# A hybrid attention and state-space layer in float32: fewer VectorE passes in the gated unit, a reciprocal moved to its last round, and search bits moved to other slots

**Profile.** One profiled execution on the slowest core, in us unless ns is written; L12 is line 12 of the kernel. 1 busy time (PEld: TensorE's weight loads), 2 busy tenths in 40 slices (PEclk: granted clock), 3 DMA queues, 4 the chain that ended last, 5 costly groups with the idle time before them and its releaser, 6 DMA issues. The chain is left out here.

```text
span 4212.3 us, 137314 instructions
## 1 busy us (share of the span) xinstructions
PE 3918.6 (93%) x60394; PEld 3198.2 (76%) x60394; DVE 2541.5 (60%) x5558; ACT 1646.6 (39%) x3548; POOL 299.3 (7%) x324
## 2 busy tenths in 40 slices
PE   4999999999999998999889799999998999596889
PEld 4888888898888887888768688888886666344754
DVE  5677777777777777767531544444543654876532
ACT  3444444444444444444321333322232233556531
POOL 3000120001200022000000000000000000000000
PEclk8999999999999999999999999999999999697999
DMA  2222222322232222222151333333332110100010
GB/s 73 83 80 82 78 63 82 88 75 80 63 87 82 80 71 69 79 79 79 36 154 46 90 95 96 96 98 100 95 90 65 34 31 16 47 1 1 1 56 35
DMA packets 525759, 290.02 MB, mean 69 GB/s; under 512 B 34544, under 2 KB 514016, under 8 KB 525216
## 3 DMA queue, kind: packets, MB, share of 16 engines
q1 hardware_dynamic: 525216, 281.90, 23.1%
HBM read 267.55 MB, written 12.58 MB: 67 GB/s over the span
## 5 line engine op out<-in xcount | busy, mean ns | idle before, releaser
L1340 PE MATMUL b_bank<-b_hR,b_wR 128*128 128x512 f32 x1024 | 399.2, 390 | 12.9 <-DVE b_wL L1345 12.9
L1340 PE MATMUL b_bank<-b_hL,b_wR 128*128 128x512 f32 x1024 | 398.9, 390 | 0.0
L1340 PE MATMUL b_bank<-b_hR,b_wL 128*128 128x512 f32 x1024 | 398.8, 389 | 0.0
L1345 DVE TENSOR_TENSOR b_wL<-latent,b_wR 128x1024 fp32r<-128x1024 f32 (+1 forms) x144 | 192.6, 1341 | 116.0 <-ACT b_wR L1423 96.4
L1050 DVE TENSOR_TENSOR a_iv_X<-a_bank,a_iv_X 128x256 f32<-128x256 f32 x256 | 108.6, 424 | 210.9 <-PE a_bank L497 210.9
L1340 PEld LDWEIGHTS b_bank<-b_hR,b_wR 128*128 128x128 f32 x1024 | 192.6, 188 | 52.9 <-issue 13.0
L762 ACT ACTIVATE a_iv<-a_bank 128x512 f32<-128x512 f32 x192 | 114.9, 598 | 296.5 <-PE a_bank L503 170.5
L1340 PEld LDWEIGHTS b_bank<-b_hR,b_wL 128*128 128x128 f32 x1024 | 192.5, 188 | 40.2
L1340 PEld LDWEIGHTS b_bank<-b_hL,b_wR 128*128 128x128 f32 x1024 | 192.6, 188 | 39.9
L1137 DVE SCALAR_TENSOR_TENSOR a_S<-a_bank,a_scr,a_pr_H 128x64 f32<-128x64 f32 x256 | 72.6, 284 | 173.9 <-PE a_bank L617 173.9
L1423 ACT ACTIVATE b_wR<-latent 128x1024 fp32r<-128x1024 f32 x128 | 134.2, 1052 | 107.7 <-issue 90.5
(11 more groups left out here) (503 smaller groups left out, 11015.3 us busy)
## 6 DMA issues: line engine op xcount, KB each, us to landing
latent<-in_b_w_in SPq DMA_DIRECT2D x128, 512.0 KB, 4.0
a_wt_k<-in_a_w_in SPq DMA_DIRECT2D x128, 256.0 KB, 2.7
a_wt_r<-in_a_w_in SPq DMA_DIRECT2D x128, 256.0 KB, 3.0
a_wt_g<-in_a_w_in SPq DMA_DIRECT2D x128, 256.0 KB, 2.7
a_wt_v<-in_a_w_in SPq DMA_DIRECT2D x128, 256.0 KB, 2.9
latent<-in_b_w_out SPq DMA_DIRECT2D x16, 1024.0 KB, 5.7
rwkv_out<-a_ybuf SPq DMA_DIRECT2D x64, 128.0 KB, 2.9
latent<-in_a_w_out SPq DMA_DIRECT2D x16, 512.0 KB, 4.1
```

Of the source, the lines that this page charges most:

```text
L1340: m = nc.tensor.matmul(o, a, b, start=(first and i == 0), stop=(last and i == 2))
L1345: return eng.tensor_tensor(l, x, rounded.bitcast(F32), ALU.subtract)
```

**Timings so far.**

| | us |
|---|---|
| time, median of 3 runs (4226.29 to 4229.31) | 4228.05 |
| the profiled execution's own time | 4213.98 |
| its span, first to last instruction | 4212.3 |
| TensorE matmul, busy | 3918.6 (93%) |
| VectorE, busy | 2541.5 (60%) |
| ScalarE, busy | 1646.6 (39%) |

**Task.**

```python
# sparse attention: an indexer scores the keys, each query keeps its top 256
index_score = einsum('bths,bth->bts', relu(idx_logits), wi)      # masked causally
_, sel = lax.top_k(index_score, 256)
c = rms_norm_2(c_kv, kv_g)                                        # the shared latent
s = einsum('bthc,btkc->bthk', q_lat, c[sel]); p = softmax(s)
att = expand(einsum('bthk,btkc->bthc', p, c[sel]), w_uv)

# gated unit behind the state-space scan
y = gelu(y)                                                       # tanh form
val, gate = split(y @ w_glu + b_glu)
ssm = val * sigmoid(gate)

mixed = concat([att * silu(gate_a), ssm * silu(gate_s)])
out = layer_norm(ALPHA * x + mixed @ w_out)
```

**Modification.** Four things change. (1) The reciprocal of latent's root mean square and the multiplication by it move on VectorE from the first of the eight GELU sub-blocks to the last round e, and have a buffer of their own (`rms`). (2) In the GELU, the scale and the offset of the tanh's argument and of 0.5·(1 + tanh) are folded: into Square's scale, into fused `scalar_tensor_tensor` operations, and into the copy that spreads y. (3) In the rounds, 0.5·(1 + tanh) of both silu gates is folded in the same way; the factors 0.5 go to the last multiplications. (4) The third search ran in slots 0 to 31; it now runs in 32 of the slots 0 to 43, leaving out those from 8 on whose head is 4, 5 or 6.

```diff
-SLOT_2 = 0
+SLOTS_2 = [k for k in range(5 * AH + 4) if k < AH or k % AH not in (AH - 4, AH - 3, AH - 2)]
...
-nc.scalar.activation(g1[j % 2][:, :], y2[:, j, :], ACT.Square)
+nc.scalar.activation(g1[j % 2][:, :], y2[:, j, :], ACT.Square, scale=math.sqrt(GELU_C0 * GELU_C1))
...
-nc.scalar.activation(sg[:, :], sg[:, :], ACT.Sqrt)
+nc.scalar.activation(rms[:, :], rms[:, :], ACT.Sqrt)
...
-ch(ts(g, g, GELU_C0 * GELU_C1, GELU_C0, ALU.mult, ALU.add))
-tt(g, g, y2[:, j, :], ALU.mult)
+stt(g, g, GELU_C0, y2[:, j, :], ALU.add, ALU.mult)
...
-ch(ts(g, g, 0.5, 0.5, ALU.mult, ALU.add))
-tt(y2[:, j, :], y2[:, j, :], g, ALU.mult)
+stt(y2[:, j, :], g, 1.0, y2[:, j, :], ALU.add, ALU.mult)
...
-nc.vector.tensor_copy(yT[:, :, j::SUB], bank[j % 2][:, 0:SSM]...)
-if j == 0:
-    v.wait_ge(s["crms"], 1)
-    v.wait_ge(s["kvg"], 16)
-    ch(nc.vector.reciprocal(sg[:, :], sg[:, :]))
-    stt(latent[:, 0, :], latent[:, 0, :], kvg[:, 0:1], sg[:, :], ALU.mult, ALU.mult)
+ts(yT[:, :, j::SUB], bank[j % 2][:, 0:SSM]..., 0.5, None, ALU.mult)
...
-ch(ts(sg[:, :], sg[:, :], 0.5, 0.5, ALU.mult, ALU.add))
-tt(sg[:, :], bank[2 + e % 2][:, :], sg[:, :], ALU.mult)
+stt(sg[:, :], sg[:, :], 1.0, bank[2 + e % 2][:, :], ALU.add, ALU.mult)
...
-ch(ts(kiT[:, :], kiT[:, :], 0.5, 0.5, ALU.mult, ALU.add))
-tt(gate_a[:, e, :], gate_a[:, e, :], kiT[:, :], ALU.mult)
+stt(gate_a[:, e, :], kiT[:, :], 1.0, gate_a[:, e, :], ALU.add, ALU.mult)
+if e == NE - 1:
+    v.wait_ge(s["crms"], 1)
+    v.wait_ge(s["kvg"], 16)
+    ch(nc.vector.reciprocal(rms[:, :], rms[:, :]))
+    stt(latent[:, 0, :], latent[:, 0, :], kvg[:, 0:1], rms[:, :], ALU.mult, ALU.mult)
...
-tt(mixed[:, NE + e, :], th[:, :], sg[:, :], ALU.mult)
+stt(mixed[:, NE + e, :], th[:, :], 0.5, sg[:, :], ALU.mult, ALU.mult)
...
-if 0 <= k - SLOT_2 < 32:
+if k in SLOTS_2:
     search.sign(act, 2)
...
-tt(mixed[:, 0:NQ, ...], po[1]..., gaT[...], ALU.mult)
+stt(mixed[:, 0:NQ, ...], po[1]..., 0.5, gaT[...], ALU.mult, ALU.mult)
...
-if 0 <= k - SLOT_2 < 32:
-    search.bit(v, 2, k - SLOT_2)
+if k in SLOTS_2:
+    search.bit(v, 2, SLOTS_2.index(k))
```

More of the change, by code:

```diff
@@ L1678 @@
 BITS_1 = ()
-SLOT_2 = 0
+SLOTS_2 = [k for k in range(5 * AH + 4) if k < AH or k % AH not in (AH - 4, AH - 3, AH - 2)]
+assert len(SLOTS_2) == 32
 class Search:
@@ L2104, in s5_block @@
             kvg = sb("kvg", [P, 1])
+            rms = sb("rms", [P, SEQ])
             PER = len(pieces) // SUB
@@ L2210, in _ @@
                             act.wait_ge(s["gelu"], j - 1)
-                        nc.scalar.activation(g1[j % 2][:, :], y2[:, j, :], ACT.Square).then_inc(s["sq"], 1)
+                        nc.scalar.activation(g1[j % 2][:, :], y2[:, j, :], ACT.Square, scale=math.sqrt(GELU_C0 * GELU_C1)).then_inc(s["sq"], 1)
                         for n in range(j * PER, j * PER + PER // 2):
@@ L2215, in _ @@
                             act.wait_ge(s["cms"], 1)
-                            nc.scalar.activation(sg[:, :], sg[:, :], ACT.Sqrt).then_inc(s["crms"], 1)
+                            nc.scalar.activation(rms[:, :], rms[:, :], ACT.Sqrt).then_inc(s["crms"], 1)
                         act.wait_ge(s["arg"], j + 1)
@@ L2251, in _ @@
                     v.wait_ge(s["css"], 1)
-                    ts(sg[:, :], bank[0][:, :], 1.0 / P, RMS_EPS, ALU.mult, ALU.add).then_inc(s["cms"], 1)
+                    ts(rms[:, :], bank[0][:, :], 1.0 / P, RMS_EPS, ALU.mult, ALU.add).then_inc(s["cms"], 1)
                     ch = Chain(v, s["v"])
@@ L2268, in _ @@
                         v.wait_ge(s["sq"], j + 1)
-                        ch(ts(g, g, GELU_C0 * GELU_C1, GELU_C0, ALU.mult, ALU.add))
-                        tt(g, g, y2[:, j, :], ALU.mult).then_inc(s["arg"], 1)
+                        stt(g, g, GELU_C0, y2[:, j, :], ALU.add, ALU.mult).then_inc(s["arg"], 1)
                         for n in range(j * PER, j * PER + PER // 2):
@@ L2273, in _ @@
                         v.wait_ge(s["th"], j + 1)
-                        ch(ts(g, g, 0.5, 0.5, ALU.mult, ALU.add))
-                        tt(y2[:, j, :], y2[:, j, :], g, ALU.mult).then_inc(s["gelu"], 1)
+                        stt(y2[:, j, :], g, 1.0, y2[:, j, :], ALU.add, ALU.mult).then_inc(s["gelu"], 1)
                         for n in range(j * PER + PER // 2, (j + 1) * PER):
@@ L2278, in _ @@
                         v.wait_ge(s["yTp"], j + 1)
-                        nc.vector.tensor_copy(yT[:, :, j::SUB], bank[j % 2][:, 0:SSM].rearrange("p (e c) -> p e c", c=P)).then_inc(s["yT"], 1)
-                        if j == 0:
-                            v.wait_ge(s["crms"], 1)
-                            v.wait_ge(s["kvg"], 16)
-                            ch(nc.vector.reciprocal(sg[:, :], sg[:, :]))
-                            stt(latent[:, 0, :], latent[:, 0, :], kvg[:, 0:1], sg[:, :], ALU.mult, ALU.mult).then_inc(s["cT"], 1)
+                        ts(yT[:, :, j::SUB], bank[j % 2][:, 0:SSM].rearrange("p (e c) -> p e c", c=P), 0.5, None, ALU.mult).then_inc(s["yT"], 1)
                     v.wait_ge(s["acc"], len(pieces))
@@ L2292, in _ @@
                         v.wait_ge(s["tg"], e + 1)
-                        ch(ts(sg[:, :], sg[:, :], 0.5, 0.5, ALU.mult, ALU.add))
-                        tt(sg[:, :], bank[2 + e % 2][:, :], sg[:, :], ALU.mult).then_inc(s["out2"], 1)
+                        stt(sg[:, :], sg[:, :], 1.0, bank[2 + e % 2][:, :], ALU.add, ALU.mult).then_inc(s["out2"], 1)
                         v.wait_ge(s["tga"], e + 1)
-                        ch(ts(kiT[:, :], kiT[:, :], 0.5, 0.5, ALU.mult, ALU.add))
-                        tt(gate_a[:, e, :], gate_a[:, e, :], kiT[:, :], ALU.mult).then_inc(s["ga"], 1)
+                        stt(gate_a[:, e, :], kiT[:, :], 1.0, gate_a[:, e, :], ALU.add, ALU.mult).then_inc(s["ga"], 1)
+                        if e == NE - 1:
+                            v.wait_ge(s["crms"], 1)
+                            v.wait_ge(s["kvg"], 16)
+                            ch(nc.vector.reciprocal(rms[:, :], rms[:, :]))
+                            stt(latent[:, 0, :], latent[:, 0, :], kvg[:, 0:1], rms[:, :], ALU.mult, ALU.mult).then_inc(s["cT"], 1)
                         v.wait_ge(s["out1"], e + 1)
@@ L2303, in _ @@
                         v.wait_ge(s["val"], e + 1)
-                        tt(mixed[:, NE + e, :], th[:, :], sg[:, :], ALU.mult).then_inc(s["out0"], 1)
+                        stt(mixed[:, NE + e, :], th[:, :], 0.5, sg[:, :], ALU.mult, ALU.mult).then_inc(s["out0"], 1)
                         for g, i in BITS_AFTER[e]:
@@ L2557, in gate @@
                         v.wait_ge(s["attT"], b + 1)
-                        tt(mixed[:, 0:NQ, b * P:(b + 1) * P], po[1][:, :].rearrange("p (j t) -> p j t", t=P), gaT[:, :, b * P:(b + 1) * P], ALU.mult).then_inc(s["mixed"], 1)
+                        stt(mixed[:, 0:NQ, b * P:(b + 1) * P], po[1][:, :].rearrange("p (j t) -> p j t", t=P), 0.5, gaT[:, :, b * P:(b + 1) * P],
+                            ALU.mult, ALU.mult).then_inc(s["mixed"], 1)
                     softmax(0)
```

**Predicted.** The prediction took VectorE to bound the GELU sub-blocks and the key-choosing attention slots. The gated unit's gain of 9 us (13, with 4 back) and the attention's 9 (16 against 7) sum to 18, giving 4210 us, range 4202 to 4219.

**Effect.** The kernel now needs 0.65% less time.

The time fell from 4227.39 to 4199.29 us, the ratio being 0.9935 with a 95% interval of 0.9923 to 0.9947.

A forecast was written before the change was run, and what follows sets the result against it.

The forecast's parts named there:

- the price of a bit in such a slot: Attention slots that choose keys: a bit costs VectorE 1.8 us with its small operations; nine slots lose one each, 16 us.
- The nine bits' new slots: Attention blocks 4 and 5: ScalarE's count and read-out make it slowest, by 0.5 to 1 us a slot, or 7 us.
- strongest counter-case: Attention: each moved bit adds its whole 3 us, 27 us, choosing slots give back 9; 4237 us; chance of slower 0.04.
- The GELU sub-blocks: Gated unit, VectorE: reciprocal and multiplication leave, 7.8 us, plus 0.78 in each of eight sub-blocks; 14 us, 13 counted.
- A fused pass: GELU sub-blocks on VectorE: each of two fused passes per sub-block grows by an estimated 0.06 us.
- The allowance for ScalarE coming short: GELU sub-blocks: only 13 of 14 us counted, since ScalarE may come short at the start.
- The rounds' folded passes: Four rounds: TensorE works without a gap from 3672.26 to 3783.9, so passes folded there buy nothing.
- The reciprocal comes back behind the last round: End of the rounds: about half of the reciprocal's 7.8 us hides under the last product, and 4 come back.
- The gated unit's part as a whole: GELU sub-blocks and rounds together: 13 us gained, 4 come back, so the gated unit gains 9 us.

**Why the prediction was too small.**

The forecast was 18 us less; the kernel got 28.1 us faster. The direction was right, and so was the reason: VectorE limits the slots that choose keys, and a bit is cheaper elsewhere. The largest miss is one term of the sum, the price of a bit in such a slot, which left out a wait. Point by point:

- **A bit in a slot that chooses keys was priced at 1.8 us; the choosing slots lost 2.3 us each. This is the step that failed.** (A slot is one token block and one head of the attention.) The forecast estimated VectorE's own operations, which take 1.6 us. What it left out is that VectorE, having counted its block, waits for ScalarE's count of the other block of the pair (a Sign pass) before it can set the bit, and in a slot bound by VectorE that wait counts in full. The trace of the kernel before had it from the start: in the nine slots concerned a bit held VectorE for 2.18 to 2.48 us, 20.8 in all, of which 6.0 were that wait. With the change these slots, timed on VectorE, fell from 44.9 to 24.1 us, 20.8 us or 2.3 each, and every one of them by what its bit had held VectorE for, within 0.01 us. With the bit only placed behind the choosing of keys, and all work the same, the waits vanished, the nine slots got 0.67 to 0.97 us shorter, and the kernel took 4223.07 us against 4228.24. So 20.8 us were gained where 16 had been forecast (22.4 where the three blocks are cut at TensorE's transpositions). TensorE's granted clock rose in the three blocks, from 0.79 to 0.89, from 0.91 to 1.00 and from 0.89 to 1.00, but it is no part of this gain: the 15 slots of these blocks that kept their bit took 50.3 us on VectorE before and after.

- **The nine bits' new slots were forecast to cost 7 us and cost 7.3**, timed on TensorE, or 5.6, timed on VectorE: on TensorE, blocks 4 and 5 grew from 30.1 and 30.0 us to 35.1 and 32.4. That the two agree is partly luck. The forecast had ScalarE, with a Sign of 1.14 us more, as the slowest engine. TensorE's waits for ScalarE's copies did rise from 2.1 to 5.9 us, but that is 3.8 us of the 7.3; most of the rest is TensorE being busy longer. Of that, 1.4 us went with the clock: in block 4 TensorE was busy for 29.4 us at a granted clock of 0.90, and for 28.0 at 0.95 in the kernel with the reciprocal put back, which has the same bits there. Nor was ScalarE the busier of the two: it was busy for 21.7 and 22.9 us in blocks 4 and 5, VectorE for 25.1 and 23.6, and ScalarE's waits for the reciprocal of the softmax's sum, which VectorE takes behind the bit, rose from 5.8 to 14.7 us. The forecast's strongest counter-case, that each bit would add its whole 3 us, did not come about. A bit held VectorE there for 2.8 us on average, but TensorE went on working beside it.

- **The GELU sub-blocks were forecast to lose 13 us and lost 14.75**, from 88.67 to 73.92. A fused pass was thought to be 0.06 us longer than the multiplication that it takes in; it took 0.69 us, as the multiplication had. The allowance for ScalarE coming short was hardly needed: VectorE had one new wait for it, of 0.49 us.

- **The rounds' folded passes buy nothing, as forecast:** TensorE's products ran back to back for 111.6 us before and 112.2 after.

- **The reciprocal comes back behind the last round, as forecast, with 3.6 us** (4 had been forecast): TensorE's gap ahead of the attention grew from 3.73 to 7.37 us. The gated unit's part as a whole, from the first scaling to the attention's first slot, is 10.3 us, where 9 had been forecast; alone it made the kernel 10.2 us faster.

**The main cause of the measured outcome** is that nine bits of the third search left slots in which VectorE was the limit: alone, this moved the time from 4228.24 to 4209.9 us, 18.3 of the 28.1 us. (The interval of the 18.3 is 11.8 to 23.7.) In the trace it is worth 15.1 us: on TensorE, blocks 1 to 3 of the attention got 22.4 us shorter and blocks 4 and 5 got 7.3 longer (on VectorE 20.8 and 5.6, which differ by nearly the same). The gated unit gives 10.3, and 1.3 lie in the output stage behind the attention, whose code is the same and whose start waits for the output weights' DMA; block 0 took 0.1 more. That makes the 26.6 us between the two traces, 8.6 more than the 18 forecast, of which the bits' price makes 4.8. The 1.5 us left to the medians' 28.1 lie within their interval, 22 to 33 us.

What stays open is the worth of the reciprocal's new place in the timed median. Put back in the first sub-block, it cost 7.4 us there and gave 3.6 back behind the rounds, but in the one execution profiled TensorE had a granted clock of 0.82 instead of 0.56 in the stage that follows, which took 3.9 us less and made up the difference.

**What to carry to other kernels.**

Where two engines share one step in lockstep, price that step from start to start on the engine that bounds the slot, with its wait for the other engine in it (here 2.3 us), and not by adding up its own instructions (1.6). Work that can run anywhere belongs in the slots where its engine has room, even where TensorE is full: timed on VectorE, nine bits gave back 20.8 us here and cost 5.6. Where it can't leave a slot, start it so that the other engine's part runs behind independent work of the waiting engine; here that took the waits, 6.0 us over nine slots, away. Passes folded where another engine ran without a gap bought nothing here, and those folded on the bounding engine nearly their whole length.

**What the runs showed of the hardware that had not been expected.**

A fused operation of two tensors on VectorE took as long as the plain multiplication where its scalar is a constant, and a little longer where the scalar is a column of one value for each partition: 0.69 against 0.75 us at 512 columns, 1.22 against 1.29 us at 1,024. The forecast had taken the longer one for all.

The stage ahead of the attention's slots, with the same products, took 26.2 us at a granted clock of 0.57 in the kernel before, 24.3 us at 0.72 with the bit placed behind the choosing of keys, and 22.6 us at 0.82 with the reciprocal put back, each time behind a gap of TensorE of 3.7 us. What set the clock there was not found.
